# New tokens' sparse attention: the distance bias as bfloat16 matmuls over three exact parts of the table

## The chip, the cores and the metric

The kernel runs on one core of a Trainium2 chip. The metric is the device time of one execution in microseconds: the median of three runs before the change is 3290.39 us (3285.43 to 3293.83).

## The reference

One inference step of a decoder trunk with two layers, for a prompt of 1024 tokens and for 8 sequences of 4 new tokens each, which attend to 1024 cached keys in pages of 128. The stage of this document is the sparse attention of layer 1 for the 32 new tokens, `attend_selected` in the reference: each new token keeps at most 256 keys chosen by an indexer, and every kept key gets a bias that depends on the bucket of its distance.

```python
def attend_selected(q, k_sel, v_sel, q_pos, key_idx, valid, tab):
    s = jnp.einsum('nqhd,nqkhd->nhqk', q, k_sel).astype(F32) * HEAD_DIM ** -0.5
    bias = jnp.take(tab, rel_bucket(q_pos[None, :, None] - key_idx), axis=0)
    s = s + bias.transpose(0, 3, 1, 2).astype(F32)
    s = jnp.where(valid[:, None], s, -jnp.inf)
    p = jax.nn.softmax(s, axis=-1)
    return jnp.einsum('nhqk,nqkhd->nqhd', p, v_sel.astype(F32))
```

`tab` is a table of 32 buckets for 8 heads, drawn at random in float32.

## The kernel before

`dsa_sample` (L3310) does this stage after `dsa_prompt` and before the output projection of layer 1. Its rows are 8 heads x 4 new tokens for each of the 8 sequences: 256 rows, in two halves of 128 (four sequences each). A half's scores are a PSUM tile `s_ps[half]` of 128 rows by 1056 columns: 1024 cached keys and 32 new ones.

Keys and values come by pages. A quad is the same page of the four sequences of a half, 128 x 512 numbers for each, 1 MB. There are 16 quads of keys (8 for each half), then 16 of values. `CachedPages` has ten slots for them; SyncE and GpSimd each send for half of every quad, as soon as the quad ten earlier has been used. Seven are loaded ahead, during the stage before.

For every key quad TensorE turns the page (`turn_keys`, L3449), ScalarE and VectorE copy the turned keys out of PSUM in turn (`keep_keys`, L3364 and L3383), and TensorE multiplies by the queries (`scores`, L3458). TensorE turns quad q+1 before it scores quad q, and PSUM holds two turned pages, so the three engines take turns.

Behind the last quad of a half stands `new_keys_and_bias` (L3463 to L3473), TensorE's work alone. It adds to the scores, in the same PSUM tile: the scores of the new keys (L3465), the mask of other sequences (L3467), the distance bias (L3471) and the mask of keys that were not chosen (L3472). The bias is a matmul: `tabr` holds for each of the 4 new positions l the table's value of each row's head, in the columns of the rows of that position and zero elsewhere; `hot` says for each key in which of 33 buckets it lies as seen from position l. The 33rd bucket carries -1e30 and stands for keys that may not be seen. For each bank of 512 columns four such matmuls, one per l, are added up, and one of `sel` (which row belongs to which token, times -1e30) and `work_s` (1 where a token leaves a key out). All operands are float32, and the profile shows each float32 matmul as two records.

VectorE then takes the maximum (L3387), ScalarE the exponential (L3368), TensorE turns the probabilities (L3478), VectorE copies them (L3391), and TensorE multiplies by the values (L3488, L3492). For half 0 the maximum and the exponential stand among the key quads of half 1; half 1's `new_keys_and_bias` stands between the two passes over values.

VectorE builds `tabr` and the new keys' mask at the stage's head, right after it has spread the queries (L3419); ScalarE sends for the constants (L3353 to L3357) before its first key copy. Every engine follows its program order; the waits are on semaphores written into the code.

Of the kernel before, what the change touches and what calls it, by code (L numbers as in the profile page):

```python
# [20 lines left out]
BF16 = mybir.dt.bfloat16  # L21
I32 = mybir.dt.int32
U8 = mybir.dt.uint8
ALU = mybir.AluOpType
# [32 lines left out]
MASKED = -1e30  # L57
LARGE = 3e38
# [25 lines left out]
def shape_constants():  # L84
# [37 lines left out]
    c["dsa_hot"] = np.stack([one_hot(rel_bucket(PAST + l - key)) for l in range(L_NEW)], 1)  # L122
    c["dsa_hot_new"] = np.stack([one_hot(rel_bucket(np.tile(l - np.arange(L_NEW), N_SEQ))) for l in range(L_NEW)], 1)
# [3186 lines left out]
def dsa_sample(nc, S, big, work, work_s, dv_new, cached):  # L3310

    probs = [work[:, half * S_COLS:(half + 1) * S_COLS] for half in range(2)]
    with ExitStack() as ctx:
# [3 lines left out]
        tabr = sb("tabr_dsa", [NB, L_NEW, P])  # L3320
        hot, hot_new = sb("hot_s", [NB, L_NEW, PAST]), sb("hot_new_s", [NB, L_NEW, TS])
        sel, other = sb("dsa_rows", [TS, 2, P]), sb("dsa_other", [P, 2, TS])
        new_mask = sb("new_taken", [TS, TS])
# [6 lines left out]
        consts, zeroed, queries_made, tables_made, hot_in, scored, complete, maxima, exps = add_sems(  # L3330
            nc, *("ds_" + x for x in ("consts", "zeroed", "queries_made", "tables_made", "hot_in", "scored", "complete", "maxima", "exps")))
# [19 lines left out]
        @block.scalar  # L3351
        def _(act):
            act.dma_start(hot[:, :, :], S.c["dsa_hot"]).then_inc(hot_in, 16)  # L3353
            act.dma_start(hot_new[:, :, :], S.c["dsa_hot_new"]).then_inc(hot_in, 16)
            act.dma_start(sel[:, :, :], S.c["dsa_rows"]).then_inc(consts, 16)
            act.dma_start(other[:, :, :], S.c["dsa_other"]).then_inc(consts, 16)
            act.dma_start(own_head[:, :], S.c["dsa_row_head"]).then_inc(consts, 16)  # L3357

            def keep_keys(q):
                if q >= 2:  # L3360
                    act.wait_ge(scored, q - 1)
                for n in (0, 2):
                    act.wait_ge(cached.turned, 4 * q + n + 1)
                    act.activation(kT[:, q % 2, n, :], t_ps[:, 0, :], ACT.Copy).then_inc(copied_even, 1)  # L3364

            def exponentials(half):
                act.wait_ge(maxima, half + 1)
                act.activation(probs[half], s_ps[half], ACT.Exp, bias=stat[:, half, 0:1], accum_out=stat[:, half, 1:2]).then_inc(exps, 1)  # L3368

            for q in range(KQ):  # L3370
                keep_keys(q)
                if q == N_PAGES:
                    exponentials(0)
            exponentials(1)

        @block.vector
        def _(dve):
# [44 lines left out]
            for l in range(L_NEW):  # L3422
                dve.tensor_copy(tabr[:, l, :].rearrange("b (n h l) -> b n h l", n=4, h=DSA_H)[:, :, :, l],
                                S.tab[:, 12:12 + DSA_H].unsqueeze(1).broadcast_to([NB, 4, DSA_H]))
            dve.tensor_copy(new_mask[:, :].rearrange("t (n l) -> t n l", n=N_SEQ),
                            work_s[:, PAST:S_KEYS].unsqueeze(1).broadcast_to([TS, N_SEQ, L_NEW])).then_inc(tables_made, 1)
            for q in range(KQ):
                keep_keys(q)
                if q == N_PAGES:
                    maximum(0)  # L3430
            dve.wait_ge(consts, 48)
# [9 lines left out]
        def _(pe):  # L3441
# [20 lines left out]
            def new_keys_and_bias(half):  # L3462
# [5 lines left out]
                for at, n in ((0, BANK), (BANK, BANK), (PAST, TS)):  # L3468
                    for l in range(L_NEW):
                        of = hot[:, l, at:at + n] if at < PAST else hot_new[:, l, :]  # L3470
                        pe.matmul(s_ps[half][:, at:at + n], tabr[:, l, :], of, start=False, stop=False)  # L3471
                    last = pe.matmul(s_ps[half][:, at:at + n], sel[:, half, :], work_s[:, at:at + n] if at < PAST else new_mask[:, :], start=False, stop=True)  # L3472
# [28 lines left out]
            for q in range(KQ):  # L3501
# [3 lines left out]
                if q == N_PAGES - 1:  # L3505
                    pe.wait_ge(tables_made, 1)
                    pe.wait_ge(consts, 48)
                    pe.wait_ge(hot_in, 32)
# [151 lines left out]
```

## Time and profile before

| what | value |
|---|---|
| median of three runs | 3290.39 us |
| profiled execution, its own time | 3298.15 us |
| span of the profiled execution, first to last instruction | 3296.5 us |
| TensorE busy (matmul) | 3047.3 us, 92% |
| VectorE busy | 1536.5 us, 47% |
| ScalarE busy | 920.8 us, 28% |
| mean granted clock of TensorE | 0.944 |

The times in the rows are microseconds from the start of the span. PE is TensorE with its matmuls, PEld its weight loads, DVE VectorE, ACT ScalarE, POOL GpSimd. A timeline row has the start, the length, engine, line, operation, the output and the inputs by name, the shapes, and in brackets how long the engine stood idle before it and for what. The stage runs from about 2267 to 2401 us. The granted clock is 1.00 where TensorE was given 2.4 GHz and 0.50 where it was given 1.2 GHz.

### The profile page before, as it was taken

The page shows a single profiled execution, that of the slowest core. Times are in us where ns is not written, and L with a number is a line of the kernel's source. Part 1 is how long each engine was busy: PE and PEld are TensorE (multiplying, and loading weights), DVE is VectorE, ACT ScalarE, POOL GpSimd, SP SyncE. Part 2 cuts the span into 40 slices and gives each one's busy share as a digit, 9 for nine tenths or more (in the row PEclk, how much of TensorE's full clock was granted, in tenths as well). Part 3 has the DMA queues.
Part 4 walks back from the last instruction along what each step waited for, and adds up shares of the span by engine and source line. Part 5 has one row for each costly group of instructions (what it writes and reads, how often), then busy time and mean ns, then how long its engine had stood idle before and what let it go on. Part 6 is the DMA issues. An engine that isn't in the chain of part 4 may idle for free. (4 is left out here: it accounts for less than half of the span.)

```text
span 3296.5 us, 47753 instructions
## 1 busy us (share of the span) xinstructions
PE 3047.3 (92%) x19749; PEld 2807.1 (85%) x19749; DVE 1536.5 (47%) x2251; ACT 920.8 (28%) x1456; POOL 153.2 (5%) x106
## 2 busy tenths in 40 slices
PE   8999789799999999997689998699889999999999
PEld 7998777599999999996488888355479999999998
DVE  4299444543322323342694869554243332342332
ACT  3155245442211111122222431464123220110110
POOL 0021100000000000000011121001100000000000
PEclk8999889899999999998698989899789999999999
DMA  5438146211111111112111010414531111111111
GB/s 157 122 126 280 47 137 192 88 55 45 45 45 45 46 43 51 42 41 83 40 39 53 14 39 15 138 56 156 173 104 45 45 45 45 45 42 48 45 47 69
DMA packets 277414, 246.50 MB, mean 75 GB/s; under 512 B 29112, under 2 KB 252281, under 8 KB 275201
## 3 DMA queue, kind: packets, MB, share of 16 engines
q1 hardware_dynamic: 263388, 198.94, 19.9%
q10 hardware_dynamic: 9894, 32.66, 2.9%
q0 software_dynamic: 4000, 13.11, 1.1%
q8 instruction: 87, 1.43, 0.2%
q14 instruction: 45, 0.37, 0.0%
HBM read 216.09 MB, written 62.44 MB: 84 GB/s over the span
## 5 line engine op out<-in xcount | busy, mean ns | idle before, releaser
L236 PE MATMUL ps<-h_given,w_parts_given 128*128 128x352 f32 x6048 | 979.8, 323 | 0.0
L236 PEld LDWEIGHTS ps<-h_given,w_parts_given 128*128 128x128 f32 x6048 | 979.0, 188 | 0.0
L236 PE MATMUL ps<-hidden_ffn,w_parts_given 128*128 128x352 f32 x4176 | 685.5, 326 | 21.0 <-DVE w_parts_given L212 21.0
L236 PEld LDWEIGHTS ps<-hidden_ffn,w_parts_given 128*128 128x128 f32 x4176 | 683.6, 190 | 22.0 <-issue 22.0
L212 DVE TENSOR_TENSOR w_parts_given<-w_given,w_parts_given 128x1024 fp32r<-128x1024 f32 (+2 forms) x154 | 181.8, 1181 | 625.7 <-ACT w_parts_given L208 625.7
L208 ACT ACTIVATE w_parts_given<-w_given 128x1024 fp32r<-128x1024 f32 (+2 forms) x154 | 157.9, 1026 | 915.8 <-PE ps L236 871.7
L1841 DVE TENSOR_TENSOR home<-home,ps 128x1056 f32<-128x1056 f32 (+1 forms) x64 | 80.3, 1254 | 432.5 <-PE ps L236 408.5
L2584 PE MATMUL ps<-h_given,w_parts_cd 128*128 128x352 f32 x864 | 151.2, 338 | 10.3 <-PEq L2499 6.4
L2584 PEld LDWEIGHTS ps<-h_given,w_parts_cd 128*128 128x128 f32 x864 | 148.0, 200 | 11.3 <-issue 7.2
L733 DVE SCALAR_TENSOR_TENSOR yT<-uT,taps,yT 128x1024 f32<-128x1024 f32 x120 | 152.8, 1274 | 0.0
L236 PE MATMUL ps<-h,w_parts_ab 128*128 128x352 f32 x720 | 124.0, 334 | 13.6 <-DVE h L583 9.2
L236 PEld LDWEIGHTS ps<-h,w_parts_ab 128*128 128x128 f32 x720 | 121.4, 196 | 15.4 <-issue 11.5
L324 PE MATMUL ps<-h,w_parts_ab 128*128 128x352 f32 x720 | 121.8, 329 | 0.0
L324 PEld LDWEIGHTS ps<-h,w_parts_ab 128*128 128x128 f32 x720 | 116.7, 188 | 4.8 <-issue 4.8
L1800 ACT ACTIVATE hidden_ffn<-home 128x1056 f32 (+1 forms) x44 | 47.8, 1087 | 228.2 <-DVE home L1854 228.2
L755 PE MATMUL ps<-w_parts_ab,h 128*128 128x256 f32 (+1 forms) x648 | 86.0, 299 | 22.1 <-issue 14.1
L755 PEld LDWEIGHTS ps<-w_parts_ab,h 128*128 128x128 f32 (+1 forms) x648 | 84.3, 197 | 24.3 <-issue 14.6
L1856 DVE TENSOR_TENSOR hidden_ffn<-home,hidden_ffn 128x1056 f32 (+1 forms) x44 | 55.4, 1259 | 59.9 <-ACT hidden_ffn L1800 59.9
L2303 DVE TENSOR_SCALAR_CACHE_REDUCE gvS<-work,key_value 128x1024 uint8<-128x1024 f32 (+4 forms) x90 | 81.7, 922 | 0.0
L212 POOL TENSOR_TENSOR w_parts_cd<-w_cd,w_parts_cd 128x1024 fp32r<-128x1024 f32 x24 | 56.6, 2368 | 456.9 <-ACT w_parts_cd L2494 244.2
L1797 ACT ACTIVATE home<-home 128x1056 f32<-128x1056 f32 x44 | 47.8, 1086 | 75.3 <-DVE home L1846 75.1
L212 POOL TENSOR_TENSOR w_parts_ab<-w_ab,w_parts_ab 128x1024 fp32r<-128x1024 f32 x18 | 52.9, 2944 | 339.8 <-ACT w_parts_ab L208 273.2
(435 smaller groups left out, 3523.7 us busy)
## 6 DMA issues: line engine op xcount, KB each, us to landing
w_given<-in_w_ffn_gate SPq DMA_DIRECT2D x44, 512.0 KB, 3.8
w_given<-in_w_ffn_up SPq DMA_DIRECT2D x44, 512.0 KB, 3.8
kv_early<-in_cache_dsa_kv SPq DMA_DIRECT2D x60, 256.0 KB, 3.4
w_given<-in_w_ffn_down SPq DMA_DIRECT2D x32, 448.0 KB, 3.8
w_ab<-in_w_in_ab SPq DMA_DIRECT2D x26, 512.0 KB, 4.3
w_cd<-in_w_in_cd SPq DMA_DIRECT2D x24, 512.0 KB, 3.9
x_spill<-home SPq DMA_DIRECT2D x2, 4224.0 KB, 13.5
home<-x_spill SPq DMA_DIRECT2D x2, 4224.0 KB
```

The lines of the kernel that those rows point to most:

```text
L208: act.activation(self.parts.hi[:, 0:kt, j, :], self.raw[:, 0:kt, j, :], ACT.Copy).then_inc(self.hi_made[j], 1)
L212: eng.tensor_tensor(self.parts.lo[:, 0:kt, j, :], self.raw[:, 0:kt, j, :], self.parts.hi[:, 0:kt, j, :], ALU.subtract).then_inc(self.lo_ma ...
L236: last = pe.matmul(S.ps[:, j * 1536 + at:j * 1536 + at + size], w[:, k, j, :], x[:, k, t:t + size], start=k == 0 and n == 0, stop=k == kt ...
L324: last = pe.matmul(S.ps[:, j * 1536 + at:j * 1536 + at + size], w[:, k, j, :], x[:, k, t:t + size], start=k == 0 and p == 0, stop=k == KD ...
L733: dve.scalar_tensor_tensor(yT[:, c, 0:SEQ], uT[:, c, t:t + SEQ], taps[:, c, t:t + 1], yT[:, c, 0:SEQ], ALU.mult, ALU.add).then_inc(conv_st ...
L755: last = pe.matmul(vps[0:m, n % 2, 0:GW], tokens(g, b, x[:, k, :]), w[:, k].rearrange("p j c -> p (j c)"), start=k == 0 and i == 0, stop=k ...
L1797: act.activation(whole, gate, ACT.Sigmoid).then_inc(sigmoid_made, 1)
L1800: act.activation(hidden.hi[:, bass.ds(i, 1), :].rearrange("p a t -> p (a t)"), whole, ACT.Copy).then_inc(hi_made, 1)
L1841: dve.tensor_tensor(x, x, slot(S, j), ALU.add).then_inc(W.free[j], 1)
L1856: dve.tensor_tensor(hidden.lo[:, bass.ds(i, 1), :].rearrange("p a t -> p (a t)"), whole, hidden.hi[:, bass.ds(i, 1), :].rearrange("p a t - ...
L2303: dve.tensor_scalar(where[0:rows, at:at + line.shape[1]], line, self.threshold(j), None, ALU.is_ge, ALU.add, accum_out=self.count[0:rows, ...
L2584: last = pe.matmul(self.ps[:, self.made % 2, 0:size], w[:, k, j, :], x[:, k, t:t + size], start=k == 0 and i == 0, stop=k == KD - 1 and i ...
```

## The change

The bias and the mask of left-out keys are computed with bfloat16 operands. The table is split into three bfloat16 parts: the value rounded, the remainder rounded, and what then remains. The three stand below one another in rows 0 to 95, and the positions are repeated three times below one another (`hot`, 97 rows), so that one matmul adds all three parts up in float32. The products are exact, since the positions are 0 or 1; they are loaded as 16-bit integers that are bfloat16's pattern of 1. Row 96 is the bucket of keys that may not be seen. The mask's operands are cast to bfloat16 (`chosen`, `left_out`, `new_mask`). The position table of the new keys is appended to that of the cached keys.

VectorE's work on the tables moves to behind its key copies of quad 1, in a function `tables`; its five steps on the split wait for one another (`chain`, which puts a wait on its own semaphore behind each). The table is fetched three times by ScalarE, ahead of the position table.

```diff
+    keys = [one_hot(rel_bucket(np.concatenate([PAST + l - key, np.tile(l - np.arange(L_NEW), N_SEQ)]))) for l in range(L_NEW)]
+    hot = np.stack(keys, 1)
+    c["dsa_hot"] = (np.concatenate([hot[0:BUCKETS]] * 3 + [hot[BUCKETS:NB]]) * BF16_ONE).astype(np.uint16)
...
-        tabr = sb("tabr_dsa", [NB, L_NEW, P])
-        hot, hot_new = sb("hot_s", [NB, L_NEW, PAST]), sb("hot_new_s", [NB, L_NEW, TS])
+        tabr, hot16 = sb16("tabr_dsa", [B3 + 1, L_NEW, P]), sb16("hot_s", [B3 + 1, L_NEW, S_KEYS + TS - L_NEW], U16)
+        hot = hot16[:, :, :].bitcast(BF16)
+        tab, rest, part = sb("tab_thrice", [B3, DSA_H]), sb("tab_rest", [B3, 2, DSA_H]), sb16("tab_parts", [B3 + 1, 3, DSA_H])
+        left_out, chosen = sb16("left_out_s", [TS, PAST]), sb16("dsa_rows_b", [TS, 2, P])
...
-            act.dma_start(hot[:, :, :], S.c["dsa_hot"]).then_inc(hot_in, 16)
-            act.dma_start(hot_new[:, :, :], S.c["dsa_hot_new"]).then_inc(hot_in, 16)
+            for i in range(3):
+                act.dma_start(tab[i * BUCKETS:(i + 1) * BUCKETS, :], S.d["rel_bias"][:, 12:12 + DSA_H]).then_inc(tab_in, 16)
+            act.dma_start(hot16[:, :, :], S.c["dsa_hot"]).then_inc(hot_in, 16)
...
-            for l in range(L_NEW):
-                dve.tensor_copy(tabr[:, l, :].rearrange("b (n h l) -> b n h l", n=4, h=DSA_H)[:, :, :, l],
-                                S.tab[:, 12:12 + DSA_H].unsqueeze(1).broadcast_to([NB, 4, DSA_H]))
-            dve.tensor_copy(new_mask[:, :].rearrange("t (n l) -> t n l", n=N_SEQ),
-                            work_s[:, PAST:S_KEYS].unsqueeze(1).broadcast_to([TS, N_SEQ, L_NEW])).then_inc(tables_made, 1)
+            def tables():
+                done = chain(dve, tab_step)
+                dve.wait_ge(tab_in, 48)
+                done(dve.tensor_copy(part[0:B3, 0, :], tab[:, :]))
+                done(dve.tensor_tensor(rest[:, 0, :], tab[:, :], part[0:B3, 0, :], ALU.subtract))
+                done(dve.tensor_copy(part[0:B3, 1, :], rest[:, 0, :]))
+                done(dve.tensor_tensor(rest[:, 1, :], rest[:, 0, :], part[0:B3, 1, :], ALU.subtract))
+                dve.memset(part[B3:B3 + 1, 2, :], MASKED)
+                done(dve.tensor_copy(part[0:B3, 2, :], rest[:, 1, :]))
+                for i in range(3):
+                    rows = slice(i * BUCKETS, (i + 1) * BUCKETS + (1 if i == 2 else 0))
+                    for l in range(L_NEW):
+                        dve.tensor_copy(tabr[rows, l, :].rearrange("b (n h l) -> b n h l", n=4, h=DSA_H)[:, :, :, l],
+                                        part[rows, i, :].unsqueeze(1).broadcast_to([BUCKETS + (1 if i == 2 else 0), 4, DSA_H]))
+                dve.wait_ge(consts, 48)
+                dve.tensor_copy(chosen[:, :, :], sel[:, :, :])
+                dve.tensor_copy(left_out[:, :], work_s[:, 0:PAST])
+                dve.tensor_copy(new_mask[:, :].rearrange("t (n l) -> t n l", n=N_SEQ),
+                                work_s[:, PAST:S_KEYS].unsqueeze(1).broadcast_to([TS, N_SEQ, L_NEW])).then_inc(tables_made, 1)
+
             for q in range(KQ):
                 keep_keys(q)
+                if q == 1:
+                    tables()
                 if q == N_PAGES:
                     maximum(0)
-            dve.wait_ge(consts, 48)
             keep_probs(0)
...
-                        of = hot[:, l, at:at + n] if at < PAST else hot_new[:, l, :]
-                        pe.matmul(s_ps[half][:, at:at + n], tabr[:, l, :], of, start=False, stop=False)
-                    last = pe.matmul(s_ps[half][:, at:at + n], sel[:, half, :], work_s[:, at:at + n] if at < PAST else new_mask[:, :], start=False, stop=True)
+                        pe.matmul(s_ps[half][:, at:at + n], tabr[:, l, :], hot[:, l, at:at + n], start=False, stop=False)
+                    last = pe.matmul(s_ps[half][:, at:at + n], chosen[:, half, :], left_out[:, at:at + n] if at < PAST else new_mask[:, :], start=False, stop=True)
```

Before, VectorE at the head of the stage builds the tables and then goes through all key copies of half 0 (`kT`, 18 of them up to the maximum); `tabr_dsa` is the table by rows, `new_taken` the new keys' mask:

```order
L3415 MEMSET tabr_dsa 33x512
L3419 COPY qb_dsa<-home 64x8x4 x8
L3423 COPY tabr_dsa<-tab 33x32 x4
L3425 COPY new_taken<-work_s 32x32
L3383 COPY kT<-ps 128x512 x18
L3387 TENSOR_REDUCE stat_s<-ps 128x1
```

In the changed kernel VectorE goes from the queries (L3427) straight to four key copies (L3391), and behind them stand (`tab_thrice` is the table as fetched, `tab_parts` its three parts, `dsa_rows_b` the tokens' rows, `left_out_s` the left-out keys):

```order
L3433 CAST tab_parts<-tab_thrice 96x8
L3434 TENSOR_TENSOR tab_rest<-tab_thrice,tab_parts 96x8
L3435 CAST tab_parts<-tab_rest 96x8
L3436 TENSOR_TENSOR tab_rest<-tab_rest,tab_parts 96x8
L3437 MEMSET tab_parts 1x8
L3438 CAST tab_parts<-tab_rest 96x8
L3442 COPY tabr_dsa<-tab_parts 32x32 x8
L3442 COPY tabr_dsa<-tab_parts 33x32 x4
L3445 CAST dsa_rows_b<-dsa_rows 32x256
L3446 CAST left_out_s<-work_s 32x1024
L3447 CAST new_taken<-work_s 32x32
L3391 COPY kT<-ps 128x512 x14
```

Five instructions became 21, and they moved from ahead of the first key copy to behind the fourth.

On TensorE, the bias block at the end of half 0 before (`hot_s` and `hot_new_s` are the positions, `work_s` the left-out keys):

```order
L3471 MATMUL ps<-hot_s,tabr_dsa 128x512 x4
L3472 MATMUL ps<-work_s,dsa_rows 128x512
L3471 MATMUL ps<-hot_s,tabr_dsa 128x512 x4
L3472 MATMUL ps<-work_s,dsa_rows 128x512
L3471 MATMUL ps<-hot_new_s,tabr_dsa 128x32 x4
```

and now:

```order
L3494 MATMUL ps<-hot_s,tabr_dsa 128x512 x4
L3495 MATMUL ps<-left_out_s,dsa_rows_b 128x512
L3494 MATMUL ps<-hot_s,tabr_dsa 128x512 x4
L3495 MATMUL ps<-left_out_s,dsa_rows_b 128x512
L3494 MATMUL ps<-hot_s,tabr_dsa 128x32 x4
```

The order and the number of the matmuls are the same; their operands are others.

## Rows read from the trace of the kernel before

**Rows 1.** Windows: length, then busy us (instructions) by engine, clock, DMA share, GB/s

```profile
2268.00:2276.00 8.00, 5.04 (x22) 4.10 (x23) 4.63 (x17) 1.41 (x3) 3.40 (x6) 0.57 0.90 257
2276.00:2290.00 14.00, 12.93 (x193) 9.93 (x192) 5.54 (x8) 4.56 (x8) 4.29 (x8) 1.00 1.04 384
2303.40:2322.50 19.10, 19.10 (x76) 8.07 (x65) 0.00 (x0) 0.00 (x0) 1.07 (x2) 0.59 0.24 82
2370.00:2376.00 6.00, 6.00 (x8) 1.99 (x7) 0.00 (x0) 0.00 (x0) 0.54 (x1) 0.50 1.04 385
2376.00:2386.00 10.00, 6.34 (x21) 4.15 (x20) 2.27 (x2) 1.23 (x2) 0.00 (x0) 0.50 0.05 20
```

**Rows 2.** Timeline of PE: bias blocks, first and last; start us, length us

```profile
2304.24 4.83 PE L3471 MATMUL ps<-hot_s,tabr_dsa 33*128 33x512 f32 x8
...
2322.52 1.97 PE L3449 MATMUL ps<-ident,kv_late 128*128 128x128 f32 x8
...
2363.68 3.70 PE L3471 MATMUL ps<-hot_s,tabr_dsa 33*128 33x512 f32 x8
...
2379.53 0.63 PE L3472 MATMUL ps<-new_taken,dsa_rows 32*128 32x32 f32 x2
```

**Rows 3.** Timeline of PE, two bfloat16 matmuls of 512 columns and what follows

```profile
2232.58 0.60 PE L3204 MATMUL ps<-decays,ident_b 128*128 128x512 bf16 x2
2233.11 1.13 PE L3207 MATMUL ps<-home 64*128 64x512 f32 x4
```

**Rows 4.** Line L3204, its weight loads: ns least, median, most

```profile
L3204 PEld LDWEIGHTS ps<-decays,ident_b x80: 95/98/118, 2112.2 to 2256.6; 128*128 128x128 bf16 x80
```

**Rows 5.** Timeline of PEld, two weight loads of the second bias block

```profile
2364.64 0.19 PEld L3471 LDWEIGHTS ps<-hot_s,tabr_dsa 33*128 33x128 f32 x1 [0.24 <-issue]
2365.07 0.19 PEld L3471 LDWEIGHTS ps<-hot_s,tabr_dsa 33*128 33x128 f32 x1 [0.24 <-issue]
```

**Rows 6.** Timeline of PE, key quads before the bias and just after it

```profile
2283.75 1.20 PE L3449 MATMUL ps<-ident,kv_early 128*128 128x128 f32 x8 [0.32 <-ACT kT L3364]
...
2287.29 1.20 PE L3449 MATMUL ps<-ident,kv_early 128*128 128x128 f32 x8 [0.31 <-ACT kT L3364]
...
2325.69 1.97 PE L3449 MATMUL ps<-ident,kv_late 128*128 128x128 f32 x8 [1.21 <-ACT kT L3364]
...
2334.92 1.20 PE L3449 MATMUL ps<-ident,kv_early 128*128 128x128 f32 x8 [0.31 <-ACT kT L3364]
```

**Rows 7.** Timeline of PE, from the turned probabilities to the end of the values

```profile
2352.19 1.09 PE L3478 MATMUL ps<-ident,work 128*128 128x128 f32 x8
...
2362.95 0.46 PE L3465 MATMUL ps<-home,qb_dsa 128*32 128x32 f32 x32
...
2382.77 1.97 PE L3478 MATMUL ps<-ident,work 128*128 128x128 f32 x8 [2.62 <-ACT work L3368]
...
2397.18 0.33 PE L3497 MATMUL ps<-ident,out_rows 128*128 128x128 f32 x1
```

**Rows 8.** Timeline of DVE: chained step, old tables, key quads

```profile
2259.59 0.16 DVE L3269 RECIPROCAL stat_dsa<-stat_dsa 128x2 f32<-128x2 f32 x1
2259.79 1.01 DVE L3272 TENSOR_SCALAR sc_dsa<-sc_dsa,stat_dsa 128x640 f32<-128x640 f32 x2
...
2270.94 0.45 DVE L3423 COPY tabr_dsa<-tab 33x32 f32<-33x32 f32 x4
2271.29 0.16 DVE L3425 COPY new_taken<-work_s 32x32 f32<-32x32 f32 x1
...
2277.89 0.69 DVE L3383 COPY kT<-ps 128x512 f32<-128x512 f32 x1 [0.75 <-PE ps L3449]
2279.99 0.69 DVE L3383 COPY kT<-ps 128x512 f32<-128x512 f32 x1 [1.41 <-PE ps L3449]
```

**Rows 9.** Lines by form, DVE: float32 to bfloat16; busy us, mean ns

```profile
L2368 DVE TENSOR_SCALAR gT<-work_s,key_value 32x1028 bf16<-32x1028 f32 x1 | 0.7, 739 | 0.0
```

**Rows 10.** DMA issues of the stage: KB each, median us to landing

```profile
own_head<-const_dsa_row_head ACTq DMA_DIRECT2D x1, 4.0 KB, 5.5
```

## What is predicted

> **What bounds the kernel now.** I read the table of windows over the stage first, then TensorE's timeline in it, then VectorE's. The stage is that of the new tokens' attention in layer 1, about 2268 to 2401 us of a span of 3296.5. In the window of the first bias block TensorE is busy 19.10 of 19.10 us while VectorE and ScalarE have done nothing at all [rows 1]: everybody waits for these matmuls, so a microsecond taken out of them is a microsecond of the path. Elsewhere in the stage TensorE is the engine that paces: 12.93 busy us in 14.00 with key quads. By the code, the stage after this one sends for its weights only when this one is over, so what is gained here isn't met by an older wait there.
>
> **The two bias blocks.** From the first position matmul to the next block's work the first one takes 2304.24 to 2322.52, 18.28 us, and the second 2363.68 to 2379.53 + 0.63, 16.48 us [rows 2]. Both hold two times four float32 position matmuls of 512 columns, two selection matmuls of 512 and five of 32 columns. After the change there are as many, in bfloat16, with 97 rows in place of 33. The nearest row of such an operation is the two bfloat16 matmuls of 512 columns whose successor starts 0.53 us after the first [rows 3], so at most 0.265 each; the loop part of it I take as 0.22, with 0.1 once. The five narrow ones I price at their weight load, 98 ns [rows 4], 0.1 each. A block is then 10 x 0.22 + 0.1 + 5 x 0.1 = 2.8 us. Bounds: 2.2 us (narrow ones nearly free) and 5.6 us (all of it at 1.2 GHz). I take 2.8, since the clock is full ahead of the first block (1.00, [rows 1]) and in all of the pass over values that leads to the second. Gain: (18.28 - 2.8) + (16.48 - 2.8) = 15.5 + 13.7 = 29.2 us, from 23.6 to 30.4 by the bounds.
>
> I assume that weight loads stay hidden. In the old block two loads begin 0.43 us apart, last 0.19 each, and the row gives the time between them as issue, not as a wait for the matmul to finish [rows 5]. The Trainium skill, page "TensorE: Matmul & The Clock Gate", section "Part 3: Packing small matmuls — row/col tiling", says that a load overlaps running matmuls only where it addresses other row groups of the array, which here would put a load before each matmul. By that rule ten loads of 0.1 us would come on top in each block, 2.0 us in all; by the trace none. The trace decides.
>
> **The clock behind the blocks.** In the first block's window the granted clock is 0.59 of full, that is mostly 1.2 GHz, though TensorE did not stop once [rows 1]. The Trainium skill, page "TensorE: Matmul & The Clock Gate", section "Part 1: The HAM clock gate", ties the lower clock to an idle engine; here it fell in a stretch without idle time. If only idleness counted, the next two terms, 2.2 us, would be nothing and the time 3264.1; the trace speaks for them.
>
> First half: between the block's end and normal pace lie two key quads. The second half of a turn recurs after 3.54 us at full clock (2283.75, 2287.29), but 2325.69 to 2334.92 is 9.23 us for two quads [rows 6]. So the low spell costs 9.23 - 7.08 = 2.15 us. With a short block the clock need not fall there, but a wait remains: maximum, exponential and a copy still stand between the block and TensorE's next full work. I put the chance that it falls anyway at one in three and count 1.4 us (bounds 0 and 2.15).
>
> Second half: probabilities to the end of the values took 2352.19 to 2362.95, 10.76 us, at full clock in half 0, and 2382.77 to 2397.18, 14.41 us, in half 1 [rows 7]: 3.65 us more. Most of this I expect to stay. Before these transposes TensorE idles 2.62 us for the exponentials [rows 7], and at the stage's start, where it also has little to do, the granted clock is 0.57 [rows 1]. I count 0.8 us (bounds: 3.6 gained, 3.6 lost should the whole pass run low).
>
> **The tables.** VectorE's five small old copies stood before the first key copy and cost the path nothing, since by the code the first key copy waits for a turned page, which TensorE makes only after the queries. The new tables come between VectorE's fourth and fifth key copy, and that is on the path: TensorE's next turn of keys needs the fifth copy.
>
> In the order printed with the change, fourteen key copies of this half are now queued behind 21 table instructions, and with the first of them TensorE.
>
> Their length: five chained steps, each waiting for the one before, at 2259.79 - 2259.59 = 0.20 each, 1.0; a memset, 0.1; twelve table copies at (2271.29 - 2270.94) / 4 = 0.09, 1.1; the cast of 1024 columns 0.74 by a 1028-column operation that reads float32 and writes bfloat16 [rows 9]; the cast of 256 columns between 0.16 (32 columns, [rows 8]) and that 0.74, I take 0.33; the small mask 0.16. Together 3.4 us. VectorE is done with its fourth copy at 2277.89 + 0.69 = 2278.58 and wanted at 2279.99 [rows 8], so 1.4 us are free and the path loses 2.0 us (bounds 1.1 and 4.4: the nineteen small steps at three-fifths of this, or at 0.25 each). Nothing makes up for it later, since TensorE, VectorE and ScalarE take turns in this loop. The pause can also drop the clock for a quad; a low spell cost 2.15 above, and I count 0.9 (bounds 0 and 2.15).
>
> Two waits stand in the tables. The constants that they wait for land 5.5 us after issue [rows 10]; they are sent for at the head of the stage, and even counted from 2270.94, where the old tables begin, they would be there by 2276.4, ahead of 2278.58. The position table grows from 33 x 4 x 1056 x 4 bytes (545 KB) to 97 x 4 x 1056 x 2 (800 KB, both from the shapes) and has until 2304 to land. ScalarE issues two transfers more, before it has anything to copy. These edits I cost at nothing; the cover is 2 us for the constants and over 20 us for the table. The memset of half as many elements at the head is also put at nothing.
>
> **The sum.** 29.2 + 1.4 + 0.8 - 2.0 - 0.9 = 28.5 us less. The profiled execution itself took 3298.15 us, for a span of 3296.5; by it the new one is 3269.7. The profiled execution lies 7.8 us above the median of the runs, 3290.39, so the prediction is 3290.4 - 28.5 = 3261.9 us.
>
> **Rivals.**
> - *Low clock throughout.* The matmuls finish so fast that TensorE is mostly waiting around them; both blocks run at 1.2 GHz (5.6 us each), the low spells stay, tables at their dear end. Gain 23.6 - 4.4 - 2.15 = 17.0: 3273.4. For it: 0.57 and 0.50 in windows of the stage in which TensorE had waits [rows 1]. Against: the stretch up to the first block runs at 1.00.
> - *Weight loads not hidden*, the rule above as a mechanism: ten loads of 0.1 us in each block, 3263.9.
> - *The value pages become the bound.* The block in half 1 hid the loading of pages: transfers keep the DMA engines full (1.04) until about 2376, then stop (0.05) [rows 1]. With the block 13.7 us shorter the pass over values spans 2369.1 to 2379.8 and reads the last quad at about 2378, so it has 2 us to spare. Should pages land 5 us later than now, 3 us go: 3265.
> - *Slower: the tables wait for their constants.* These are queued on ScalarE's DMA queue behind the larger position table, and pages fill the DMA engines until 2290 [rows 1]. VectorE would hold up its key copies and so the whole loop, one for one. Landing at 2290 costs 9 us, 3271; it decides from 2309 on, where the gain is used up, and at 2320 the time is 3301. Against: the 5.5 us above.
> - *The matmuls do not get cheaper*, bfloat16 over 97 rows at the price of float32 over 33. Then only the tables' 2.9 us count: 3293.3. Rows 3 speak against.
>
> **How the numbers follow.** Forecast 0.67, low clock 0.15, weight loads 0.07, pages 0.05, constants 0.03 (most of it below 3290), unchanged matmuls 0.03. The range from 3253 to 3274 takes in the bounds of the clock and table terms, the first rival, and the 4 us by which runs of one kernel differ here; some 0.15 are left out. A change of under 0.3% (9.9 us) can't be told from none: faster 0.94, same 0.04, slower 0.02.
>
> **What would show it.** Each block 2.2 to 3.2 us from its first position matmul to the next work; position matmuls of 512 columns starting about 0.22 us apart; one TensorE wait of 2 to 4 us for VectorE in the third key quad; value quads of half 1 without a DMA wait; the granted clock 1.00 through the first block. I am wrong if the blocks stay above 6 us, if that wait exceeds 5 us, or if the stage's end does not move forward by 20 us.

## The result, and where the time went

The changed kernel takes 3295.71 us (median of nine runs, 3291.41 to 3300.15), the kernel before 3285.43 in nine runs beside them; the ratio is 1.0033, with an interval of 1.0019 to 1.0046. The forecast was 3261.9, which is 28.5 less than the 3290.39 of the three earlier runs; measured are 10.3 more. The profiled execution of the changed kernel took 3299.43 us for a span of 3297.7, 3.7 us above its median.

I measure the stage from the end of the last copy of the prompt's output on ScalarE (2258.92, first row of the second fence) to the end of VectorE's last placement of the new tokens' output. It was 133.8 us long and is now 144.0: 10.2 us more, about the whole difference of the medians (10.3).

The windows of the changed kernel, with the columns of [rows 1] (length, busy us and instructions of PE, PEld, DVE, ACT, POOL, then the clock, the DMA share and GB/s):

```profile
2262.00:2270.00 8.00, 1.97 (x8) 1.57 (x8) 1.08 (x3) 0.00 (x0) 2.58 (x5) 0.50 0.90 261
2270.00:2282.00 12.00, 0.00 (x0) 0.00 (x0) 0.00 (x0) 0.28 (x1) 0.00 (x0) 0.50 0.26 95
2290.00:2312.00 22.00, 0.83 (x6) 0.42 (x4) 2.18 (x15) 1.03 (x2) 0.55 (x1) 0.61 0.19 67
2338.40:2341.40 3.00, 3.00 (x18) 1.16 (x18) 0.00 (x0) 0.00 (x0) 0.88 (x2) 1.00 0.85 242
```

Two stretches stand out in which TensorE does nothing: 0.00 busy us of 12, and 0.83 of 22. In both the DMA engines are mostly idle too (0.26 and 0.19), so it is not the bandwidth of all of them that is waited for. In [rows 1] TensorE had 12.93 of 14.00 at this place. The last window is the first bias block: 3.00 of 3.00 at a granted clock of 1.00, where before it was 0.59; so the rival of a low clock throughout didn't come.

The first idle stretch, in the timeline (ACTq are the DMAs that ScalarE issues, with the time an issue held it):

```profile
2258.64 0.28 ACT L3298 ACTIVATE home<-ps 128x128 f32<-128x128 f32 x1 [0.59 <-PE ps L3231]
...
2260.51 0.31 ACTq L3362 DMA_DIRECT2D hot_s<-const_dsa_hot  x1
...
2260.85 12.96 ACTq L3363 DMA_DIRECT2D dsa_rows<-const_dsa_rows  x1
...
2273.84 4.17 ACTq L3364 DMA_DIRECT2D dsa_other<-const_dsa_other  x1
2278.05 3.62 ACTq L3365 DMA_DIRECT2D own_head<-const_dsa_row_head  x1
2281.72 0.60 ACT L3372 ACTIVATE kT<-ps 128x512 f32<-128x512 f32 x1 [22.81 <-issue]
...
2282.37 0.90 PE L3473 MATMUL ps<-ident,kv_early 128*128 128x128 f32 x3 [17.94 <-ACT kT L3372]
```

ScalarE issues the position table `hot_s` in 0.31 us, and then stands 12.96 us in the issue of the 32 KB behind it, 4.17 and 3.62 in the next two. Its first key copy starts at 2281.72, after 22.81 us that the profile calls issue, and TensorE's next key matmuls wait 17.94 us for that copy. In the kernel before, these three issues took 0.36, 0.44 and 0.45 us.

The second idle stretch, on VectorE and TensorE:

```profile
2288.90 0.17 DVE L3433 CAST tab_parts<-tab_thrice 96x8 bf16<-96x8 f32 x1
...
2311.18 0.28 DVE L3445 CAST dsa_rows_b<-dsa_rows 32x256 bf16<-32x256 f32 x1 [19.79 <-DMA own_head<-const_dsa_row_head]
...
2312.08 0.67 DVE L3391 COPY kT<-ps 128x512 f32<-128x512 f32 x1
...
2312.80 1.12 PE L3473 MATMUL ps<-ident,kv_early 128*128 128x128 f32 x4 [21.66 <-DVE kT L3391]
```

VectorE begins the table work at 2288.90, and once the table is split and spread it waits 19.79 us for `own_head`, the last of the constants. Its fifth key copy comes at 2312.08 and TensorE waits 21.66 us. The reason is in the DMA issues (KB, median us from issue to landing):

```profile
hot_s<-const_dsa_hot ACTq DMA_DIRECT2D x1, 800.2 KB
...
dsa_rows<-const_dsa_rows ACTq DMA_DIRECT2D x1, 32.0 KB, 18.3
...
own_head<-const_dsa_row_head ACTq DMA_DIRECT2D x1, 4.0 KB, 33.1
```

`own_head`, 4 KB, needed 5.5 us before [rows 10] and now 33.1. The table in front of it on ScalarE's queue got slow. ScalarE's queue is q10; the first row is the kernel before while its table loads (2268 to 2272.5), the second the changed kernel between 2292 and 2310, where only the table is left (packets, MB, share of 16 engines):

```profile
q10 hardware_dynamic: 200, 0.59, 52.4%
```

```profile
q10 hardware_dynamic: 40, 0.34, 4.7%
```

4.7% of sixteen engines is less than one engine. By the DMA records of the trace (one for each packet, with its queue, size and times), the 97 rows of the table, 8448 bytes each, go one after the other from 2261.8 to 2310.1, 48.3 us, some 0.50 us a row; the 33 rows of the kernel before, 16 KB each, went eleven or twelve at a time, in 3.6 us. The same records show what the constants wait for. Of the 128 packets of `own_head`, 120 move between 2282.3 and 2282.5, right behind its issue, and the last eight, a sixteenth, at 2310.3, right behind the table's last row. The last eight of the 128 packets of `dsa_other` and the last two of the 32 of `dsa_rows` move at 2310.1 to 2310.3 as well. (The page gives 18.3 us to landing for `dsa_rows`, but its last packets moved only then.) So fifteen sixteenths of each constant pass freely, and one sixteenth stands behind the table: the table is on one DMA engine of the sixteen.

What the change was to bring is there as well. The two bias blocks:

```profile
2338.47 1.03 PE L3494 MATMUL ps<-hot_s,tabr_dsa 97*128 97x512 bf16 x4
...
2341.35 1.09 PE L3473 MATMUL ps<-ident,kv_late 128*128 128x128 f32 x8
2344.52 1.09 PE L3473 MATMUL ps<-ident,kv_late 128*128 128x128 f32 x8 [2.08 <-ACT kT L3372]
...
2351.50 1.20 PE L3473 MATMUL ps<-ident,kv_early 128*128 128x128 f32 x8 [0.31 <-ACT kT L3372]
```

```profile
2380.09 1.03 PE L3494 MATMUL ps<-hot_s,tabr_dsa 97*128 97x512 bf16 x4
...
2382.85 0.18 PE L3495 MATMUL ps<-new_taken,dsa_rows_b 32*128 32x32 bf16 x1
```

2338.47 to 2341.35 is 2.88 us and 2380.09 to 2382.85 + 0.18 is 2.94, where [rows 2] give 18.28 and 16.48. So 28.9 us were gained in the blocks. Stretch by stretch: from the start of the stage to the first block TensorE needed 37.01 us and now needs 79.55, 42.5 more, of which the two waits are 17.94 + 21.66 = 39.6; the blocks are 28.9 shorter, the stretch between them 2.4 (41.16 to 38.74), the one behind the second 1.0 (20.90 to 19.90). Together that is the 10.2 measured.

### The profile page after: what moved, and what is told of

The parts are those of the page before. It is cut to its first block and busy times, and to the rows that moved or that the text cites. A ratio compares the mean times of both kernels' runs of the same rounds, so it can differ in the third digit from the quotient of the medians.

```text
span 3297.7 us, 47695 instructions
## 1 busy us (share of the span) xinstructions
PE 3005.0 (91%) x19704; PEld 2785.2 (84%) x19719; DVE 1538.7 (47%) x2267; ACT 920.7 (28%) x1456; POOL 153.3 (5%) x106
## 5 line engine op out<-in xcount | busy, mean ns | idle before, releaser
L2587 PE MATMUL ps<-h_given,w_parts_cd 128*128 128x352 f32 x864 | 150.9, 338 | 10.3 <-PEq L2502 6.4
L239 PE MATMUL ps<-h,w_parts_ab 128*128 128x352 f32 x720 | 122.4, 331 | 14.2 <-DVE h L586 9.8
L758 PEld LDWEIGHTS ps<-w_parts_ab,h 128*128 128x128 f32 (+1 forms) x648 | 83.8, 196 | 23.7 <-issue 14.1
L3473 PE MATMUL ps<-ident,kv_early 128*128 128x128 f32 x208 | 34.8, 317 | 46.6 <-DVE kT L3391 21.7
L3473 PEld LDWEIGHTS ps<-ident,kv_early 128*128 128x128 f32 x208 | 26.1, 160 | 54.8 <-ACT kT L3372 24.3
```

The source lines that it names most:

```text
L239: last = pe.matmul(S.ps[:, j * 1536 + at:j * 1536 + at + size], w[:, k, j, :], x[:, k, t:t + size], start=k == 0 and n == 0, stop=k == kt ...
L758: last = pe.matmul(vps[0:m, n % 2, 0:GW], tokens(g, b, x[:, k, :]), w[:, k].rearrange("p j c -> p (j c)"), start=k == 0 and i == 0, stop=k ...
L2587: last = pe.matmul(self.ps[:, self.made % 2, 0:size], w[:, k, j, :], x[:, k, t:t + size], start=k == 0 and i == 0, stop=k == KD - 1 and i ...
L3473: last = pe.transpose(t_ps[:, i % 2, f * P:(f + 1) * P], cached.slot(q)[:, n, f * P:(f + 1) * P], S.ident[:, :])
```

## The experiments

Theory A: the number of rows of the table's transfer decides. A transfer would be shared by the largest number of DMA engines, up to 16, that divides its rows, and 97 has no divisor up to 16 but 1. Theory B: it is the 16-bit elements, or the 8448-byte rows. Theory C: the three fetches of the small table, 32 bytes a row, jam ScalarE's queue. The summary first; runs of one kernel differ by several us, so the stage, by the same two marks, is the finer measure.

| kernel | rows of the table's transfers | all rows moved in, us | own_head lands after, us | stage, us | time, us |
|---|---|---|---|---|---|
| before | 33 | 3.6 | 5.5 | 133.8 | 3285.43 |
| changed | 97 | 48.3 | 33.1 | 144.0 | 3295.71 |
| e1_split | 96 + 1 | 5.5 | 10.6 | 106.8 | 3260.67 |
| e2_rows98 | 98 | 7.4 | 13.8 | 110.1 | 3259.72 (one run) |
| e8_rows95 | 95 + 2 | 14.9 | 20.1 | 116.8 | 3273.22 (one run) |
| e5_before31 | 31 + 2 (kernel before) | 35.1 | 40.7 | 140.7 | 3290.65 (one run) |
| e9_rows61 | 61 + 36 | 36.5 | 38.5 | 134.4 | 3293.29 (one run) |
| e10_rows79 | 79 + 18 | 42.5 | 36.4 | 140.7 | 3293.05 (one run) |

**e1_split: the same rows in two transfers.**

```diff
-            act.dma_start(hot16[:, :, :], S.c["dsa_hot"]).then_inc(hot_in, 16)
+            act.dma_start(hot16[0:B3, :, :], S.c["dsa_hot"][0:B3]).then_inc(hot_in, 16)
+            act.dma_start(hot16[B3:B3 + 1, :, :], S.c["dsa_hot"][B3:B3 + 1]).then_inc(hot_in, 16)
...
-                    pe.wait_ge(hot_in, 16)
+                    pe.wait_ge(hot_in, 32)
```

> Theory A (number of rows): the position table's 97 rows went out one after another, 0.55 us each and some 50 us in all, because 97 rows can't be shared out evenly; its 33 rows before went out about ten at a time. Sent as 96 rows and 1 row they go out side by side: own_head lands within 8 us instead of 33.1, no ScalarE DMA issue takes over 1 us (12.96 before), VectorE's 19.8 us wait for own_head is gone, the stage (last output copy of the prompt's attention to the last placed output) takes 105 us instead of 144, the time is 3257. Theory B (16-bit elements or rows of 8448 bytes are slow to move): nothing changes, 144 us and 3296. Theory C (the three fetches of the table in 32-byte rows, queued ahead, hold the queue up): nothing changes either.

Ratio to before 0.993 (0.9915 to 0.9944), six runs. Its timeline:

```profile
2256.25 0.32 ACTq L3363 DMA_DIRECT2D hot_s<-const_dsa_hot  x1
...
2257.42 1.50 ACTq L3366 DMA_DIRECT2D own_head<-const_dsa_row_head  x1
...
2265.47 0.17 DVE L3434 CAST tab_parts<-tab_thrice 96x8 bf16<-96x8 f32 x1
...
2268.91 0.67 DVE L3392 COPY kT<-ps 128x512 f32<-128x512 f32 x1
...
2269.64 1.07 PE L3474 MATMUL ps<-ident,kv_early 128*128 128x128 f32 x4 [1.92 <-DVE kT L3392]
...
2270.63 1.94 PE L3483 MATMUL ps<-kT,qb_dsa 128*32 128x128 f32 x32
...
2294.59 1.03 PE L3495 MATMUL ps<-hot_s,tabr_dsa 97*128 97x512 bf16 x4
...
2297.47 1.09 PE L3474 MATMUL ps<-ident,kv_late 128*128 128x128 f32 x8
```

The issues behind the 96 rows, of which the first and the last are shown, take 0.32 to 1.50 us, `own_head` lands 10.6 us after issue (I had expected under 1 and within 8), VectorE's table work runs through from 2265.47 to 2268.91 without a wait, and TensorE waits 1.92 us instead of 39.6. That is what theory A expects: elements, row length and fetches are as they were, so by B and C the waits would have stayed.

**e2_rows98: one row of zeros more, still one transfer.**

```diff
-    c["dsa_hot"] = (np.concatenate([hot[0:BUCKETS]] * 3 + [hot[BUCKETS:NB]]) * BF16_ONE).astype(np.uint16)
+    c["dsa_hot"] = (np.concatenate([hot[0:BUCKETS]] * 3 + [hot[BUCKETS:NB], 0 * hot[BUCKETS:NB]]) * BF16_ONE).astype(np.uint16)
...
-        tabr, hot16 = sb16("tabr_dsa", [B3 + 1, L_NEW, P]), sb16("hot_s", [B3 + 1, L_NEW, S_KEYS + TS - L_NEW], U16)
-        hot = hot16[:, :, :].bitcast(BF16)
+        tabr, hot16 = sb16("tabr_dsa", [B3 + 1, L_NEW, P]), sb16("hot_s", [B3 + 2, L_NEW, S_KEYS + TS - L_NEW], U16)
+        hot = hot16[0:B3 + 1, :, :].bitcast(BF16)
```

> The table gets a 98th row of zeros, which no matmul reads, and goes in one transfer. Theory A: 98 rows can be shared out (14 times 7), so the stage is about 105 us as with the split. Theory B and C: 144 us.

One row more makes the transfer 41 us shorter: it went up to fourteen or fifteen rows at once. The stage was 5 us longer than expected, because `own_head` still came late for VectorE:

```profile
2269.62 0.28 DVE L3445 CAST dsa_rows_b<-dsa_rows 32x256 bf16<-32x256 f32 x1 [3.07 <-DMA own_head<-const_dsa_row_head]
```

**e3_wide: the same 97 rows as 32-bit words.**

```diff
-    c["dsa_hot"] = (np.concatenate([hot[0:BUCKETS]] * 3 + [hot[BUCKETS:NB]]) * BF16_ONE).astype(np.uint16)
+    c["dsa_hot"] = np.ascontiguousarray((np.concatenate([hot[0:BUCKETS]] * 3 + [hot[BUCKETS:NB]]) * BF16_ONE).astype(np.uint16)).view(np.int32)
...
-        tabr, hot16 = sb16("tabr_dsa", [B3 + 1, L_NEW, P]), sb16("hot_s", [B3 + 1, L_NEW, S_KEYS + TS - L_NEW], U16)
+        tabr, hot16 = sb16("tabr_dsa", [B3 + 1, L_NEW, P]), sb16("hot_s", [B3 + 1, L_NEW, (S_KEYS + TS - L_NEW) // 2], I32)
```

> The same 97 rows of 8448 bytes, declared as 32-bit integers on both sides. Theory A: unchanged, own_head 33 us, stage 144 us. Theory B, if the 16-bit elements are the cause: stage about 105 us.

3295.32 us (one run), stage 145.0, `own_head` 32.6 after issue, and ScalarE's issues as in the changed kernel:

```profile
2255.31 13.21 ACTq L3363 DMA_DIRECT2D dsa_rows<-const_dsa_rows  x1
```

Theory B falls in its part on 16-bit elements; that rows of 8448 bytes are slow by themselves is ruled out by e1_split and e2_rows98, which have the same rows.

**e4_last: the table behind the small constants.**

```diff
-            act.dma_start(hot16[:, :, :], S.c["dsa_hot"]).then_inc(hot_in, 16)
             act.dma_start(sel[:, :, :], S.c["dsa_rows"]).then_inc(consts, 16)
             act.dma_start(other[:, :, :], S.c["dsa_other"]).then_inc(consts, 16)
             act.dma_start(own_head[:, :], S.c["dsa_row_head"]).then_inc(consts, 16)
+            act.dma_start(hot16[:, :, :], S.c["dsa_hot"]).then_inc(hot_in, 16)
```

> The position table is sent for behind the three constants instead of ahead of them. Theory A: the constants land within 7 us, ScalarE's first key copy isn't held up and VectorE's tables don't wait, but the table itself still takes some 50 us, so that TensorE waits about 15 us for it ahead of the first bias block: stage about 120 us. Theory C: the queue is held up as before, 140 us or more. That the tables on VectorE are long by themselves: 140 us or more.

The constants land in 3.0 to 4.2 us behind the same three small fetches, so theory C falls. The wait moves to the bias block, and I had put it too small (15 us; stage 120). The table needed 56.5 us instead of 48.3; the DMA share while it moved was 0.63, and 0.38 in the changed kernel, so more pages moved beside it. That they made the difference is not shown. TensorE waited for the table:

```profile
2319.53 0.66 PE L3489 MATMUL ps<-home,qb_dsa 128*32 128x32 f32 x32 [23.27 <-DMA hot_s<-const_dsa_hot]
...
2320.57 1.89 PE L3494 MATMUL ps<-hot_s,tabr_dsa 97*128 97x512 bf16 x4
```

23.27 us of waiting, and the block behind it runs at about half pace, at a granted clock of 0.50 (2320.5 to 2325.7): four position matmuls 1.89 us, not 1.03. Stage 133.8, time 3287.23 (one run): no gain left.

**e8_rows95: a row count whose largest divisor is five.**

```diff
-            act.dma_start(hot16[:, :, :], S.c["dsa_hot"]).then_inc(hot_in, 16)
+            act.dma_start(hot16[0:95, :, :], S.c["dsa_hot"][0:95]).then_inc(hot_in, 16)
+            act.dma_start(hot16[95:97, :, :], S.c["dsa_hot"][95:97]).then_inc(hot_in, 16)
...
-                    pe.wait_ge(hot_in, 16)
+                    pe.wait_ge(hot_in, 32)
```

> The position table in two transfers, of 95 rows and of 2. Theory A in the form that a transfer goes to as many engines as the greatest number up to 16 that divides its rows (95 = 5 times 19): five rows at a time, so that the table takes some 10 to 13 us (5.5 us with 96 rows, 48 us with 97); own_head lands at about 14 us, VectorE waits a few us for it in the tables, stage 108 to 112 us. Theory A in the form that only a single leftover row matters, or that an odd number is enough for one at a time: 5.5 us, or 48 us and a stage above 140.

95 is 5 x 19, and five to six rows went at once: 14.9 us, between 5.5 and 48.3. So it is a divisor, not whether the number is even. The size was off again: VectorE waited longer than I had reckoned.

```profile
2282.94 0.28 DVE L3446 CAST dsa_rows_b<-dsa_rows 32x256 bf16<-32x256 f32 x1 [9.50 <-DMA own_head<-const_dsa_row_head]
```

**e5_before31: the kernel before, with 31 + 2 rows.**

```diff
-            act.dma_start(hot[:, :, :], S.c["dsa_hot"]).then_inc(hot_in, 16)
+            act.dma_start(hot[0:31, :, :], S.c["dsa_hot"][0:31]).then_inc(hot_in, 16)
+            act.dma_start(hot[31:NB, :, :], S.c["dsa_hot"][31:NB]).then_inc(hot_in, 16)
...
-                    pe.wait_ge(hot_in, 32)
+                    pe.wait_ge(hot_in, 48)
```

> The kernel before, with its float32 position table sent as 31 rows and 2 rows instead of 33. Theory A: 31 is prime, so the rows go one after another; at twice the bytes of a row, some 1.1 us apart, the table takes about 30 us instead of 3.6 and own_head lands 25 to 35 us after its issue instead of 5.5. Nobody needs it before the first bias block, 36 us into the stage, so the stage stays at 134 us, within 3. If 16-bit rows were needed for the slow transfer: own_head at 5.5 us.

The slow transfer comes without anything else of the change: 31 rows one at a time, 35.1 us. I had expected the stage within 3 us of 134, since nothing waits for `own_head` early in this kernel. It lost 6.9, by another way:

```profile
2293.08 3.50 PE L3450 MATMUL ps<-ident,kv_late 128*128 128x128 f32 x16 [6.76 <-DMA kv_late<-in_cache_dsa_kv]
```

TensorE waits 6.76 us for a key page. By the DMA records, SyncE's queue, which sends half of every quad, moved only six page packets (2 KB each) from 2275.7 to 2282.9, and each of them went just ahead of a row of the table (2276.89 and the row at 2277.03, 2277.93 and 2278.08, 2278.82 and 2278.95). The same goes for its four packets from 2285.1 to 2288.4; around these stretches it moved up to about a hundred in a microsecond. So the last packets of these pages stood on the table's engine and took turns with its rows. No TensorE wait in this stage of the kernel before was for a page.

**e9_rows61 and e10_rows79: what holds ScalarE up.** In e5_before31 and e8_rows95 ScalarE's issues behind the table took under 0.5 us each, in the changed kernel up to 12.96. The edit is that of e8_rows95 with 61 and 79 in place of 95.

> The position table in two transfers of 61 and 36 rows. Both theories say that the 61 rows go one at a time (some 30 to 35 us by the 0.50 us a row of the changed kernel), so that own_head lands some 36 us after issue, VectorE's tables wait for it and the stage takes about 130 us. They part on ScalarE. Theory 'room': ScalarE is held up only when more rows are queued on one DMA engine than there is room for. In the changed kernel the issue of dsa_rows ended when 24 of the 97 rows had gone (12.0 us at 0.50), those of dsa_other and own_head 8 rows later each, so there is room for 73 rows ahead of an issue and each later transfer takes as much of it as 8 rows. Then here the 36-row transfer and dsa_rows are issued in under 0.6 us each, dsa_other in 1 to 2 us, own_head in about 4, and the first key copy of ScalarE starts within 9 us of its last prompt copy. Rival 'slow transfer': any transfer that goes row by row for tens of us holds the next issue up: then one of the issues behind the 61 rows takes 6 us or more.

> The position table in two transfers of 79 and 18 rows; the 79 go one at a time, about 40 us, own_head lands some 43 us after issue or is issued later by as much as ScalarE is held up, stage about 138 us. Theory 'room' (73 rows, 8 for each later transfer): the issue of the 18-row transfer takes about 3 us, those of dsa_rows, dsa_other and own_head about 4 each, some 15 in all against 20.75 in the changed kernel. Rival 'slow transfer' (the hold-up goes with the length of the transfer, not with the room): the issue behind the 79 rows takes 79/97 of 12.96, that is about 10.5 us, and the sum is about 17 or more.

ScalarE's issues behind the 61 rows, and behind the 79:

```profile
2261.52 0.37 ACTq L3363 DMA_DIRECT2D hot_s<-const_dsa_hot  x1
2261.92 0.37 ACTq L3364 DMA_DIRECT2D dsa_rows<-const_dsa_rows  x1
...
2262.80 1.80 ACTq L3366 DMA_DIRECT2D own_head<-const_dsa_row_head  x1
```

```profile
2257.53 2.49 ACTq L3363 DMA_DIRECT2D hot_s<-const_dsa_hot  x1
2260.06 3.80 ACTq L3364 DMA_DIRECT2D dsa_rows<-const_dsa_rows  x1
2263.89 2.17 ACTq L3365 DMA_DIRECT2D dsa_other<-const_dsa_other  x1
2266.09 5.67 ACTq L3366 DMA_DIRECT2D own_head<-const_dsa_row_head  x1
```

Behind 61 rows only the last issue is longer, 1.80 us (expected: 1 to 2 for dsa_other and about 4 for the last), and even that is no sign of the slow transfer: in e1_split, without one, the same issue took 1.50. `own_head` landed 38.5 us after issue, and VectorE waited 27.9 us for it:

```profile
2301.31 0.28 DVE L3446 CAST dsa_rows_b<-dsa_rows 32x256 bf16<-32x256 f32 x1 [27.92 <-DMA own_head<-const_dsa_row_head]
```

Behind 79 rows the issues take 2.49, 3.80, 2.17 and 5.67, 14.1 in all for some 15 expected, and 2.49 where the rival wanted 10.5. So the length of the transfer does not hold ScalarE up (35.1 and 36.5 us in e5_before31 and e9_rows61 did not), the rows that are queued do: 61 such rows ahead of an issue are let through, with 79 and 97 the issuing engine stands still. The 73 of the changed kernel lie between. That each later transfer takes the room of eight rows fits in sum and not issue by issue. What the limit is made of (rows, bytes or packets) was not tried: these three kernels have the same row length. The stages, 134.4 and 140.7, were some 4 and 3 us above what I had expected.

The hold-up is not a cost on top of the wait for `own_head`. Counted from the start of the stage, `own_head` lands after 16.8 us in e2_rows98, 23.2 in e8_rows95, 41.7 in e9_rows61, 46.9 in e10_rows79, 51.9 in e3_wide and 52.2 in the changed kernel. The stage ends 91.8 to 93.8 us after the landing in all six, in the three where ScalarE was held up (e10_rows79, e3_wide, the changed kernel) as in the three where it was not. The landing alone sets the length of the stage.

**e7_mask32: the mask left in float32** (e1_split without the casts of `chosen` and `left_out`, with the mask matmuls reading `sel` and `work_s`).

```diff
...
-                    last = pe.matmul(s_ps[half][:, at:at + n], chosen[:, half, :], left_out[:, at:at + n] if at < PAST else new_mask[:, :], start=False, stop=True)
+                    last = pe.matmul(s_ps[half][:, at:at + n], sel[:, half, :], work_s[:, at:at + n] if at < PAST else new_mask[:, :], start=False, stop=True)
```

> The position table in two transfers, the distance bias in bfloat16, but the mask of left-out keys in float32 as before the change: no casts of dsa_rows and left_out on VectorE. Each mask matmul of 512 columns takes 0.85 us instead of 0.32, so a block takes 1.3 us more (4.2 instead of 2.9), and VectorE's tables 0.8 us less: stage 108.5 us instead of 106.8, time 3262.

```profile
2300.87 1.03 PE L3493 MATMUL ps<-hot_s,tabr_dsa 97*128 97x512 bf16 x4
2301.83 1.12 PE L3494 MATMUL ps<-work_s,dsa_rows 32*128 32x512 f32 x2
...
2305.43 0.77 PE L3472 MATMUL ps<-ident,kv_late 128*128 128x128 f32 x5
```

A block takes 2300.87 to 2305.43, 4.56 us for 2.88; a float32 mask matmul of 512 columns takes 1.06 from its start to the next, a bfloat16 one 0.32 (I had expected 0.85 and a block of 4.2). The time is 3266.98 us (one run) and the stage 109.8, 3.0 more than e1_split. Up to 1.05 us of that is a wait that e1_split did not have:

```profile
2275.33 0.17 DVE L3446 COPY new_taken<-work_s 32x32 f32<-32x32 f32 x1 [1.05 <-DMA own_head<-const_dsa_row_head]
```

The two blocks are 3.4 us longer, and the casts that fall away were 0.95 (0.28 and 0.67): the casts, although they lie on VectorE's path, cost less than they bring.

**e6_spread: e1_split with the table work in three pieces**, behind quads 1, 2 and 3.

```diff
...
-                if q == 1:
-                    tables()
+                if q in (1, 2, 3):
+                    (tables, spread, masks)[q - 1]()
```

> The position table in two transfers (96 rows and 1), and VectorE's tables in three pieces: the split behind key quad 1 (1.1 us), the twelve copies behind quad 2 (1.4 us), the casts behind quad 3 (0.9 us). If the 3.5 us of tables in one place cost TensorE what its rows show (wait of 1.92 us in quad 2 and a quad at 1.2 GHz behind it, 3.6 us over three quads of 3.54), each piece now fits the 1.4 us that VectorE has free in a quad: the wait falls to the 0.3 us of other quads, stage 103 us instead of 106.8, time 3257. If the loop made it up elsewhere, nothing changes: 106.8 us, 3261.

```profile
2270.49 1.22 PE L3478 MATMUL ps<-ident,kv_early 128*128 128x128 f32 x8 [0.32 <-ACT kT L3373]
...
2274.06 1.19 PE L3478 MATMUL ps<-ident,kv_early 128*128 128x128 f32 x8 [0.32 <-ACT kT L3373]
...
2277.60 1.20 PE L3478 MATMUL ps<-ident,kv_early 128*128 128x128 f32 x8 [0.31 <-ACT kT L3373]
```

The quads recur every 3.55 us with waits of 0.31 to 0.32: the pause of 1.92 us and the low spell behind it are gone (granted clock 1.00 from 2268 to 2285). Stage 103.3; 3257.93 us in five runs, ratio 0.9912 (0.9898 to 0.9925). This is the best version here, better than both kernels; that it beats e1_split by its 2.7 us is likely by the stage and not settled by the intervals.

## Why the prediction was wrong, step by step

**The step that failed** is the last one on the tables: "The position table grows ... to ... (800 KB, both from the shapes) and has until 2304 to land ... These edits I cost at nothing; the cover is 2 us for the constants and over 20 us for the table." It asked how many bytes move and not how many engines move them. By bytes the table grew by half; by rows it went from 33, which moved eleven or twelve at a time in 3.6 us, to 97, which moved one at a time in 48.3, and a sixteenth of each constant came behind them. In the prediction's sum the tables were to cost 2.9 us; they cost 42.5, from the start of the stage to the first block, and every other term came out within 1 us: the blocks 28.9 for 29.2, the stretch between them 2.4 for 1.4, the one behind the second 1.0 for 0.8. The Trainium skill, page "DMA: Bandwidth & Descriptors", section "Why a DMA increments its semaphore by 16 and not by 1", says that a transfer uses the largest number of engines up to 16 that divides its outermost count on both sides. The runs agree, by the rows that go at once, for 31, 33, 61, 79, 95, 96, 97 and 98. The prediction drew on another page of the Trainium skill and not on this one.

**The constants' 5.5 us** [rows 10] were taken as a property of that transfer. They were those of what stood ahead of it on its queue: 5.5 us behind 33 rows, 10.6 behind 96 + 1, 33.1 behind 97.

**"ScalarE issues two transfers more, before it has anything to copy"**: true, but its issuing can stand still. That part was in no rival. TensorE stood 17.94 of its 39.6 us in it, but it added nothing by the landings above: without it VectorE would have come to its tables earlier and waited there for the same `own_head`, as in e9_rows61.

**The rival that came true** is "the tables wait for their constants". It put the turning point at a landing at 2309. `own_head` landed at 2311.2; the stage of the changed profile begins 8.3 us earlier (2258.92 for 2267.23), so in the old profile's times that is 2319.5. For 2320 the rival has 3301, 10.6 more than the 3290.39 it starts from, so some 10.1 for 2319.5; the medians differ by 10.3. Its path and its price of one for one were right, its chance of 0.03 was not. That the two numbers agree this closely is in part luck: by it the tables cost some 41.5 us (10.1 + 28.5 + 2.9) and they cost 42.5, while the other terms came out 0.9 better than forecast. It gave pages as what would fill the DMA engines; they were in fact mostly idle.

**The other terms** could be read once the table was split, in e1_split:

| term | predicted | e1_split |
|---|---|---|
| a bias block | 2.8 us, gain 29.2 for both | 2.88 and 2.94, gain 28.9 |
| length of the table work | 3.4 us | 2265.47 to 2268.91, 3.4 |
| TensorE's wait for it | 2.0 | 1.92 |
| with the clock behind that pause | 2.9 | three quads 2265.66 to 2279.88, 14.2 for 10.6: 3.6 |
| clock behind block 0 | 1.4 gained | two quads 2300.64 to 2309.12, 8.48 for 9.23: 0.75 |
| clock in half 1 | 0.8 gained | values 14.0 for 14.4: 0.4 |

The sum is 28.9 - 3.6 + 0.75 + 0.4 = 26.5 for a forecast of 28.5; the stage gained 27.0, the medians 24.2 (18 to 28 by the interval of the ratio). So the forecast for a table that lands in time was some 1.5 to 2 us too good by the stage. The rows of the clock term behind block 0:

```profile
2300.64 1.97 PE L3474 MATMUL ps<-ident,kv_late 128*128 128x128 f32 x8 [2.08 <-ACT kT L3373]
2302.54 1.70 PE L3483 MATMUL ps<-kT,qb_dsa 128*32 128x128 f32 x32
...
2309.12 1.20 PE L3474 MATMUL ps<-ident,kv_early 128*128 128x128 f32 x8 [0.31 <-ACT kT L3373]
```

The spell stayed low, 1.97 and 1.70 us for matmuls that take 1.20 and 1.08 later. The granted clock was 0.55 from 2300.6 to 2304.2. In the changed kernel itself the same two quads ran at full pace (2344.52 to 2351.50, shown with the first block above, is 6.98 us, with a granted clock of 1.00): the term came out at 0.75 in one kernel and at 2.25 in another with the same block. Why the clock fell in one and not in the other is left open.

**Weight loads.** Ten loads of 0.1 us not hidden would have made a block 3.8 us. It took 2.9; four position matmuls take 0.96 us up to the start of the mask's (2300.87 to 2301.83 in the rows of e7_mask32), 0.24 each: here the loads stayed hidden, as [rows 5] had it. **Pages:** in e1_split and e6_spread no TensorE wait of 0.5 us or more in the stage was for a page, so that rival did not come; neither did unchanged matmuls.

## What to carry to other kernels

Price a DMA by its rows as well as its bytes: find the largest divisor up to 16 of the number of rows, and where it is small, split the transfer or pad it (96 + 1 rows took 5.5 us, 98 took 7.4, 97 took 48.3; all of this on ScalarE's queue). A landing time read from the trace belongs to a place in a queue; when what stands ahead changes, price it again, and put the issuing engine's own next work among those who wait. A cover of "2 us" on a wait that a whole loop hangs on deserves more than a chance of 0.03.

## What the runs showed of the chip that I had not expected

- One row more or less changes a transfer of 800 KB by a factor of six to nine: 5.5 us (96 rows), 48.3 (97), 7.4 (98).
- Issuing is not free behind a slow transfer: 12.96 us for the issue of 32 KB behind 97 rows that go one at a time, 2.5 for the first issue behind 79, 0.4 behind 61. It hid behind the wait for the landing.
- A transfer that goes row by row holds up a sixteenth of each constant behind it on its queue (the last eight of 128 packets at 2310.3, the others by 2282.5), and, in one run, a page on another queue: its packets took turns with the table's rows, and TensorE waited 6.76 us (e5_before31).
- The same bfloat16 block took 2.88 us behind busy key quads (granted clock 1.00) and 5.1 us (2320.57 to 2325.70, four matmuls 1.89 for 1.03, granted clock 0.50) behind a wait of 23.27 us.
